# Prompt attention: row blocks of two heads in one step

### Which function is being tuned?

```python
logits = einsum('bthd,btkhd->bthk', q, kg) * HEAD_DIM ** -0.5    # 8 heads of 64, 1,024 prompt queries
logits = where(dist >= 0, logits + rel_bias[rel_bucket(dist)], NEG)
p = softmax(logits, axis=-1)
out = einsum('bthk,btkhd->bthd', p, vg)
```

### Which lines change?

The loops go over pairs of heads and row blocks (32 steps) instead of heads and row blocks (64). A step computes logits of both heads, one on partitions 0 to 63 and one on 64 to 127, alternating; each head has its own pair of PSUM banks, and the next step's logits wait for both reductions of this one. VectorE reduces both, then handles two sampled-key rows. The values follow for both heads, one chain after the other, and stand ahead of the transposes of the step. The buffer of transposed probabilities holds two heads by four row blocks instead of one head by eight. The finished heads are copied out by pairs.

```diff
-            def logits(m):
-                h, i = divmod(m, NT)
-                n, lo = (i + 1) * P, (h % 2) * HD
-                if m >= 2:
-                    pe.wait_ge(s_L, m - 1)
...
+            def logits(step_):
+                c, i = divmod(step_, NT)
+                n = (i + 1) * P
+                if step_:
+                    pe.wait_ge(s_L, 2 * step_)
                 near = max(n - 2 * P, 0)
                 for a in range(0, n, 512):
+                    b = min(n, a + 512)
+                    for e in range(2):
+                        r = slice(e * HD, (e + 1) * HD)
+                        nc.tensor.matmul(ps[:, 2 * e + a // 512, 0:b - a], qT[r, c, i * P:(i + 1) * P], kT[r, c, a:b],
+                                         start=True, stop=True)
+                for e in range(2):
+                    for a in range(0, n, 512):
+                        s, b = max(a, near), min(n, a + 512)
+                        if s < b:
+                            first = s - (n - 2 * P)
+                            ins = nc.tensor.matmul(ps[:, 2 * e + a // 512, s - a:b - a], ident, bn[:, 2 * c + e, first:first + b - s],
+                                                   start=False, stop=True, skip_group_check=True)
+                    ins.then_inc(s_S, 1)
...
+            def pair_values(step_):
...
+                pe.wait_ge(s_Te, turned_after(2 * step_ + 1))
+                for e in range(2):
+                    r = slice(e * HD, (e + 1) * HD)
+                    for k in range(i + 1):
+                        a, b = max(i - 1, k) * P, (i + 1) * P
+                        q = a % 512
+                        ins = nc.tensor.matmul(ps[r, 6 + a // 512, q:q + b - a], v_pair[:, c % 2, k, r], pT[:, e, k, q:q + b - a],
+                                               start=(k == 0), stop=(k == i), skip_group_check=True)
                 ins.then_inc(s_pv, 1)
...
-            for m in range(H * NT):
-                h, i = divmod(m, NT)
-                if m + 1 < H * NT:
-                    logits(m + 1)
-                pe.wait_ge(s_N, m + 1)
-                for blocks in probs_groups(i):
...
-                if m and i % 2 == 0:
-                    head_values(*((h, i - 1) if i else (h - 1, NT - 1)))
+            for step_ in range(PAIRS * NT):
+                if step_ + 1 < PAIRS * NT:
+                    logits(step_ + 1)
+                if step_ and step_ % 2 == 0:
+                    pair_values(step_ - 1)
+                for e in range(2):
+                    m = 2 * step_ + e
+                    pe.wait_ge(s_N, m + 1)
+                    for blocks in probs_groups(step_ % NT):
...
+            for step_ in range(PAIRS * NT):
+                for e in range(2):
+                    m = 2 * step_ + e
                     dve.wait_ge(s_S, m + 1)
                     if m >= 2:
                         dve.wait_ge(s_T, turned_after(m - 2))
...
+                    nc.vector.tensor_tensor_reduce(out=rb[:, e, 0:n], in0=ps[:, 2 * e:2 * e + 2, :].rearrange("p a n -> p (a n)")[:, 0:n],
...
+                key_product(2 * step_)
+                invert_sum(2 * step_)
+                key_dots(2 * step_)
+                invert_sum(2 * step_ + 1)
+                key_product(2 * step_ + 1)
+                key_dots(2 * step_ + 1)
...
+            for step_ in range(PAIRS * NT):
+                c, i = divmod(step_, NT)
+                for e in range(2):
...
+                for e in range(2):
...
+                g = evacuate_probs(act, step_, g)
+                if c and i == 0:
+                    place_heads(c - 1)
+            place_heads(PAIRS - 1)
```

More of the change, by code:

```diff
@@ L205, in program @@
         mx = view("scd", W, 3 * W)
-        pT = view("iqT", NT * SEQ).rearrange("p (k q) -> p k q", k=NT)
+        pT = view("iqT", NT * SEQ).rearrange("p (e k q) -> p e k q", e=2, k=NT)
         v_pair = arena[:, at["z"]:at["z"] + 2 * NT * P].rearrange("p (s k n) -> p s k n", s=2, k=NT)
@@ L461, in turned_after, with evacuate_probs @@
         def turned_after(m):
-            h, i = divmod(m, NT)
[L464 to L468, removed]
-            for blocks in probs_groups(i):
[L470 to L474, removed]
+            return sum(len(probs_groups(j // 2 % NT)) for j in range(m + 1))
+        def evacuate_probs(act, step, g):
+            i = step % NT
+            if step >= 4:
+                act.wait_ge(s_pv, (step - 4) // 2 + 1)
+            for e in range(2):
+                for blocks in probs_groups(i):
+                    act.wait_ge(s_T, g + 1)
+                    n, a = len(blocks), blocks[0]
+                    nc.scalar.activation(pT[:, e, a:a + n, (i % 4) * P:(i % 4 + 1) * P], ps[:, 4 + g % 2, 0:n * P].rearrange("p (k q) -> p k q", k=n),
+                                         ACT.Copy).then_inc(s_Te, 1)
+                    g += 1
             return g
@@ L585, in load_pair @@
                 if c >= 2:
-                    sp.wait_ge(s_pv, (c - 1) * NT)
+                    sp.wait_ge(s_pv, (c - 1) * (NT // 2))
                 sp.dma_start(v_pair[:, c % 2, :, :],
@@ L600, in _ @@
                         load_pair(h // 2 + 1)
-            sp.wait_ge(s_po, H)
+            sp.wait_ge(s_po, PAIRS)
             sp.dma_start(own_v[0:SROWS, :], io["v_s"][0].rearrange("b t h d -> (b t) (h d)")).then_inc(s_vnl, 16)
-            sp.wait_ge(s_po, H)
+            sp.wait_ge(s_po, PAIRS)
             for half in range(2):
@@ L853, in _ @@
             gather_values(0, 0)
-            pool.wait_ge(s_po, H)
+            pool.wait_ge(s_po, PAIRS)
             gather_values(1, 1)
@@ L1022, in _, with place_heads @@
                                  ps[0:SROWS, 5, :].rearrange("p (b h q) -> p b h q", b=SB, h=H), ACT.Copy).then_inc(s_ln, 1)
[L1025 to L1033, removed]
+            def place_heads(c):
+                act.wait_ge(s_pv, (c + 1) * (NT // 2))
+                nc.scalar.activation(mixT[:, PAIRS + c, 0:SEQ], ps[:, 6:8, :].rearrange("p a n -> p (a n)"), ACT.Copy).then_inc(s_po, 1)
+            g = 0
+            for step_ in range(PAIRS * NT):
+                c, i = divmod(step_, NT)
+                for e in range(2):
+                    m = 2 * step_ + e
                     act.wait_ge(s_L, m + 1)
@@ L1036, in _ @@
                         act.wait_ge(s_N, m - 1)
[L1037 to L1048, removed]
+                    l = rb[:, e, 0:(i + 1) * P]
+                    nc.scalar.activation(l, l, ACT.Exp, scale=-1.0, bias=neg_max[:, e:e + 1], accum_out=sums[:, e:e + 1]).then_inc(s_E, 1)
+                for e in range(2):
+                    m = 2 * step_ + e
+                    l = rb[:, e, 0:(i + 1) * P]
+                    act.wait_ge(s_inv, m + 1)
+                    nc.scalar.activation(l, l, ACT.Copy, scale=inv[:, e:e + 1]).then_inc(s_N, 1)
+                g = evacuate_probs(act, step_, g)
+                if c and i == 0:
+                    place_heads(c - 1)
+            place_heads(PAIRS - 1)
             nc.scalar.activation(view("rbuf", SROWS * H).rearrange("p (h b t) -> p h b t", h=H, b=SB)[0:ST],
@@ L1348, in _, with key_product, key_dots, invert_sum @@
             dve.wait_ge(s_topk, NT - 2)
[L1349 to L1361, removed]
+            def key_product(r):
+                dve.wait_ge(s_kg[r % 4], 32 * (r // 4 + 1))
+                dve.wait_ge(s_qr[r % 4], 16 * (r // 4 + 1))
+                if r:
+                    dve.wait_ge(s_kd, r)
+                nc.vector.scalar_tensor_tensor(out=prod.rearrange("p (c n) -> p c n", c=2), in0=kv[:, r % 4, :].rearrange("p (c n) -> p c n", c=2),
+                                               scalar=HD ** -0.5, in1=qrow[:, r % 4, :].unsqueeze(1).to_broadcast([P, 2, W]),
+                                               op0=ALU.mult, op1=ALU.mult).then_inc(s_kp, 1)
+            def key_dots(r):
+                dve.wait_ge(s_kp, r + 1)
+                nc.vector.tensor_reduce(lg[:, :, r * H:(r + 1) * H], prod.rearrange("p (c h d) -> p c h d", c=2, h=H),
+                                        AX_X, ALU.add).then_inc(s_kd, 1)
+            def invert_sum(m):
+                dve.wait_ge(s_E, m + 1)
+                nc.vector.reciprocal(inv[:, m % 2:m % 2 + 1], sums[:, m % 2:m % 2 + 1]).then_inc(s_inv, 1)
+            for step_ in range(PAIRS * NT):
+                i = step_ % NT
+                n = (i + 1) * P
+                for e in range(2):
+                    m = 2 * step_ + e
                     dve.wait_ge(s_S, m + 1)
@@ L1364, in _ @@
                         dve.wait_ge(s_T, turned_after(m - 2))
-                    l = rb[:, m % 2, 0:n]
                     mask = causal if i == 0 else near_mask if i == 1 else view("score", n, sc_off[i])
[L1367 to L1377, removed]
+                    nc.vector.tensor_tensor_reduce(out=rb[:, e, 0:n], in0=ps[:, 2 * e:2 * e + 2, :].rearrange("p a n -> p (a n)")[:, 0:n],
```

(37 more changed lines are left out.)

### What does the profiler show before the change?

How to read it: one execution, slowest core, us unless ns; L and a number is a source line. 1 busy time by engine, 2 the same in 40 slices (tenths; PEclk the granted TensorE clock), 3 DMA queues, 4 the chain that set the end, 5 groups by cost and what they waited for, 6 DMA issues and landing times.

```text
span 2060.8 us, 22428 instructions
## 1 busy us (share of the span) xinstructions
PE 1827.9 (89%) x7858; PEld 1255.7 (61%) x7858; DVE 1062.9 (52%) x1675; ACT 675.3 (33%) x1172; POOL 504.8 (24%) x748
## 2 busy tenths in 40 slices
PE   4998777999998299998698779999999999899997
PEld 4644333444443255554233259999999999787775
DVE  3035897599998778887200223333333333345444
ACT  2135566410101146565011223232322332333333
POOL 3100334100048256665577300000000000000000
PEclk6799898999999579999799879999999999999999
DMA  5102211111100457765977401111111110643433
GB/s 163 61 0 64 49 42 41 64 41 69 49 0 5 125 174 219 223 203 166 330 226 236 135 26 41 41 45 47 43 49 41 41 41 20 223 143 112 162 113 107
DMA packets 116663, 205.09 MB, mean 100 GB/s; under 512 B 13138, under 2 KB 65730, under 8 KB 116454
## 3 DMA queue, kind: packets, MB, share of 16 engines
q1 hardware_dynamic: 90774, 122.70, 19.2%
q0 software_dynamic: 24800, 80.51, 13.0%
q10 hardware_dynamic: 1024, 1.05, 0.2%
HBM read 187.26 MB, written 16.80 MB: 99 GB/s over the span
## 4 chain that ended last, share of the span: by engine, by line
PE 61%; DVE 18%; ACT 6%; POOL 6%; issue 5%; DMA 2%; SPq 1%; DVEq 1%; ACTq 0%; POOLq 0%
PE ps L1818 26%; PE ps L1849 13%; PE ps L1548 7%; POOL arena L828 5%; DVE arena L1280 4%; DVE arena L1283 4%; DVE arena L1278 4%; PE ps L1715 3%; PE ps L1585 2%; PE ps L1765 1%; ACT arena L978 1%; PE ps L1633 1%; PE ps L1695 1%; DVE arena L1369 1%; PE ps L1732 1%
## 5 line engine op out<-in xcount | busy, mean ns | idle before, releaser
L1818 PE MATMUL ps<-hT_part,ffn_weight_parts 128*128 128x364 f32 (+1 forms) x3168 | 529.4, 330 | 4.7 <-DVE ffn_weight_parts L1459 4.7
L1818 PEld LDWEIGHTS ps<-hT_part,ffn_weight_parts 128*128 128x128 f32 x3168 | 529.1, 189 | 4.9 <-issue 4.9
L1548 PE MATMUL ps<-arena 128*128 128x512 f32 (+3 forms) x1008 | 415.1, 575 | 3.2 <-DVE arena L1196 3.2
L1548 PEld LDWEIGHTS ps<-arena 128*128 128x128 f32 (+1 forms) x1008 | 191.5, 208 | 217.0 <-issue 212.8
L1849 PE MATMUL ps<-w_down_parts,gated_parts 128*128 128x512 f32 (+1 forms) x1188 | 276.4, 396 | 15.0 <-DVE arena L1512 9.1
L1849 PEld LDWEIGHTS ps<-w_down_parts,gated_parts 128*128 128x128 f32 (+1 forms) x1188 | 219.8, 185 | 71.3 <-issue 16.0
L828 POOL DMA_INDIRECT arena<-in_cache_k,arena x128 | 163.5, 1277 | 120.9 <-DVE arena L1373 60.8
L1498 DVE TENSOR_TENSOR w_down_parts<-arena,w_down_parts 128x1024 fp32r<-128x1024 f32 x66 | 80.8, 1225 | 160.0 <-ACT gated_parts L1135 160.0
L1473 DVE TENSOR_SCALAR arena<-arena 128x1024 f32 (+3 forms) x44 | 22.8, 561 | 233.2 <-ACT arena L1110 233.2
L828 POOL DMA_INDIRECT arena<-in_cache_v,arena x128 | 123.6, 965 | 66.3 <-issue 39.3
L1765 PE MATMUL ps<-arena 128*128 128x512 f32 (+1 forms) x288 | 132.0, 613 | 0.0
(11 more groups left out here) (267 smaller groups left out, 2198.0 us busy)
## 6 DMA issues: line engine op xcount, KB each, us to landing
arena<-in_w_down SPq DMA_DIRECT2D x66, 512.0 KB, 3.6
arena<-sampled_queries SPq DMA_DIRECT2D x64, 256.0 KB, 4.0
arena<-in_w_in SPq DMA_DIRECT2D x6, 2048.0 KB, 8.2
arena<-in_w_gate SPq DMA_DIRECT2D x22, 512.0 KB, 3.8
arena<-in_w_up SPq DMA_DIRECT2D x22, 512.0 KB, 3.8
arena<-in_x_prompt SPq DMA_DIRECT2D x8, 512.0 KB, 4.5
arena<-in_w_o SPq DMA_DIRECT2D x2, 2048.0 KB, 16.7
arena<-in_x_prompt SPq DMA_DIRECT2D x1, 4096.0 KB, 30.5
```

Of the source, the lines that this page charges most:

```text
L1548: ins = nc.tensor.matmul(ps[0:r, bank_of(n), 0:width], xT[:, k, t * P:t * P + r], w[:, k, :], start=(k == 0), stop=(k == KD - 1))
L1818: ins = nc.tensor.matmul(ps[:, 3 * w + g, 0:e - a], w_parts[w][:, i, k * P:(k + 1) * P], hT[j][k][:, a:e], start=(k + n == 0), stop=(k + n ...
```

### How long did it take before?

| | |
|---|---|
| time, median of 3 runs | 2062.75 us |
| profiled execution, its own time | 2062.56 us |
| its span in the profile | 2060.8 us |
| TensorE busy | 1827.9 us (89%) |
| VectorE busy | 1062.9 us (52%) |
| ScalarE busy | 675.3 us (33%) |
| GpSimd busy | 504.8 us (24%) |
| prompt attention, from its first logits to the last head's output | 732.4 to 979.0 us of the span |

### What happened to the run time?

Slower: a run takes 0.93% more time than it did.

The changed kernel took 2084.93 us (median of 4 runs, 2080.08 to 2086.22) against 2063.4 us for the kernel before (median of 4 runs: 2061.87 to 2064.05 us, and one of 9622.57 us that stands apart). The ratio over the fast runs on record is 1.0093, 95% interval 1.0075 to 1.0112; the two medians divided give 1.0104. The profiled execution took 2084.63 us; its span is 2082.7 us, 21.9 us more than before.

A forecast was written before the change was run, and what follows sets the result against it. VectorE's floor was to bound odd steps, TensorE's work ahead of the transposes steps 0 and 6. 64 us a pair gave 15 us more; one 3.38 us end chain and delay passed on made about +19, 2082 us (2064 to 2101).

The forecast's parts named there:

- the forecast's mechanism: Attention, even steps: both heads' value products precede the transposes VectorE needs before reducing next logits into the same buffers.
- step 6: TensorE's 2 x 1.70 us logits, 2 x 0.64 bias, 2 x 2.52 values: 9.7 us, VectorE ready after 5.2; transposes about 1 more.
- step 0: Small logits and bias, about 2 us, and values of 2 x 3.38: about 8.8 us; transposes add about 1.
- step 4: Even step of a pair: loses some 2 us, and the transposes behind add about 1 us.
- Step 7: Odd step of a pair: should run near VectorE's floor, set by sampled-key rows, reciprocals and logit reductions.
- the logits ahead of the transposes of step 6: TensorE's next logits for both heads, priced one after the other at 2 x 1.70 us.
- the overlap of the row halves: Two heads' logits overlapping in TensorE: if it happens, returns about 3 us of a pair.
- Serial logits: Two heads' logits without overlap in TensorE: 64 to 67 us per pair of heads, against 60.2.
- the clock: TensorE's granted clock in the attention stage: the prediction gave it no term.
- One more chain of values at the end: End of attention: last value products, two heads' chains behind the last transposes, add one 3.38 us chain.
- A kernel below the one before: Row halves overlap fully, values fit in VectorE's time: pair 57 us, kernel about 2050; no separate chance given.

### Why the forecast of a slightly slower kernel held, and which of its terms missed

The forecast was +19 us, to 2082 us (2064 to 2101), no gain in sight; measured were +21.5 us, 2084.93 us.

**The cause.** The change joins the row blocks of two heads into one step. In every even step TensorE then computes both heads' values before it transposes the step's probabilities, and within a step everything waits for those transposes: VectorE may not reduce the next logits into the same two buffers, and ScalarE copies the transposed blocks out before it takes the next exponentials. VectorE is idle 14.0 us of a 65.0 us pair, 13.3 of it waiting for transposes, where two single heads took 60.2 us with 9.6 idle. With the values moved behind the transposes (and the copy of the finished pair a step later, which VectorE had not waited for) the kernel took 2048.77 us, 36 us less than the changed one and 0.8% less than the one before; the waits for transposes fell from 13.3 to 2.1 us a pair. This is the main cause, shown by that move.

**Where the forecast's mechanism was too narrow.** It held VectorE up through the probability buffers alone. With a second pair of buffers alone the kernel took 2080.23 us: the wait moved to the reciprocals (26.1 us in two pairs), because ScalarE's copies held back the exponentials. With the buffers and the copies a step later it took 2057.01 us; what keeps that 8 us above the kernel with the values moved was not followed. And in the single-head kernel, which has alternate buffers and late copies, values ahead of the transposes gave 2061.05 us, ratio 0.9984: the order by itself costs nothing. The loss needs the order and a step that closes in itself, whose buffers are freed and whose copies are made before the next step goes on.

**Stall by stall.** A pair has eight steps, 0 to 7, of 128 to 1,024 keys. Forecast for step 6 were 4.5 us of waiting plus 1 for the transposes; measured were 3.5 and 0.2 us. The values took 4.3 us rather than 5.0 and the logits ahead 2.0 rather than 3.4. For step 0 the forecast had 8.8 us of TensorE work ahead of the transposes, so 3.6 us of waiting and 1 more; measured were 5.5 us, with logits and bias there at half clock (3.2 us, not 2; granted clock 0.50). For step 4, 2 and 1 were forecast, 1.1 and 0.5 measured. Step 7 was to run without a stall and had 1.5 us, its 16 transposes taking 3.9 us at half clock (0.50 granted). The forecast's stalls add up to 13.1 us a pair, the waits for transposes measured 13.3: the total agrees while its parts do not, and that is in part luck.

**Three terms missed.** The first is a row misread: the logits ahead of the transposes of step 6 were priced at 1.70 us a head, which is the row block of 896 keys. That step computes the logits of 1,024 keys, and one head of these took 1.98 us in the kernel before, so two heads one after the other cost nearly 4 us and not 3.4.

The second is the overlap of the row halves, carried as an uncertain 3 us a pair. It is real and full: two heads' logits of 1,024 keys took 1.99 us. Serial logits were forecast at 64 to 67 us a pair; with each head's bias put directly behind its logits, so that nothing overlaps, a pair took about 87 us (the same logits at 900.67 and 987.82 us of the span) and the kernel 2174.28 us. The clock fell with it, to 0.62 to 0.72 in four stretches of the stage, so what serial logits cost at full clock is not shown.

The third is the clock, which the forecast had at nothing: the sum took every duration from rows at a granted clock of 1.00, and in the changed kernel it was 0.87 over a pair. TensorE's longest wait for another engine between 742 us and the end of the stage was 0.8 us in the kernel before and 4.0 us in the changed one, where its waits for VectorE ahead of the logits, up to 2.6 us, add up to 43.2 us; that these waits lowered the clock was not tried. An estimate of its price from two stalls: in step 0, 3.2 us of logits and bias against 0.70 + 1.13 us for the same work at full clock in the kernel with the values moved, and the 1.5 us of step 7, together some 3 us a pair, or about 12 of the 23.0 us that the stage lost. No run took the clock alone away.

The sum took 64 us a pair, the low end of its span for serial logits. The overlap shortened that and the clock lengthened it, and 65.0 us were left: that the two nearly cancelled is luck.

**The end of the stage.** One more chain of values at the end was forecast at 3.4 us; the last value products took 8.34 us where the last ones before took 3.47, so 4.9 us, at a granted clock of 0.73 over them.

**The other side.** A kernel below the one before was forecast as possible, at 2050 us, if the row halves overlap fully and the values fit in VectorE's time. The first held (1.99 us for two heads, 1.98 for one), the second did not, with 14.0 us of a pair idle on VectorE; with the values moved the kernel took 2048.77 us at 58.0 us a pair.

### What carries over to other kernels?

Work that nothing in this step needs belongs behind the work that releases the next one's buffers: ask of each engine's program order what the other engines wait for, and put that first. When two iterations are joined into one step, count again what was double-buffered across the old iterations, in memory and in the order of each engine's program; here a buffer added at one hand-over only moved the wait to the next. Before a row is used as a price, check which shape it stands for: the logits one row block on took 1.98 us and not the 1.7 that were read. And durations taken at a granted clock of 1.00 did not hold where the clock was 0.87: look at the granted clock of each stretch before adding them.

### What did the runs show of the hardware that was not expected?

- With products on row halves issued next to each other, two heads' logits of 2 x 1,024 keys took 1.99 us at full clock, as long as one head's 1,024 keys in the kernel before (1.98 us); with other products between them they took 3.77 + 3.78 us at half clock.
- In that second order TensorE was busy 9.75 of 9.80 us without its clock leaving 0.50, after a wait of only 1.30 us; the kernel before ran the same 64-row products one head at a time at 1.00 from 742 us to the end of the stage, busy 27.4 of 30.1 us in one head. What sets the clock apart in the two was not tried.
